# Expert loop of an MoE step: half of the token tiles summed in PSUM by a one-hot product instead of scattered and read back

## The chip, the cores and the metric

The kernel runs on one core of one Trainium2 chip. The metric is device microseconds of one launch; all arithmetic is in 32-bit floats. "DVE" is VectorE, "ACT" ScalarE, "POOL" GpSimd, "PE" TensorE, "SP" the engine that issues most DMAs.

## The reference, cut to what matters

One decoder layer over 512 prompt tokens and 8 x 4 sample tokens (D = 1024). The change is all in its last part, the mixture of experts:

```
scores = sigmoid(h @ w_router)                     # 128 experts
idx    = top_k(scores + b_router, 8)
gate   = scores[idx] / sum(scores[idx]) * 2.5
for each expert e, for each of its tokens t:
    routed[t] += gate * ((silu(h[t] @ w_e1[e]) * (h[t] @ w_e3[e])) @ w_e2[e])
shared = (silu(h @ w_s1) * (h @ w_s3)) @ w_s2
y = layer_norm(ALPHA * h + shared + routed)
```

Every expert has three matrices of 1 MB (w_e1 and w_e3 are 1024 x 256, w_e2 is 256 x 1024), 403 MB in all. There are 512 + 32 = 544 tokens with 8 experts each, so 4352 (token, expert) rows of 1024 floats, 4 KB each.

## The kernel before, in words

The tokens stand in five tiles (TILES, L44): four of 128 prompt tokens, and one of 40 rows with the 32 sample tokens. The stages before the experts (projections, recurrence, attention, merge, first norm, router) end at about 825 us; nothing in them changes but the last few microseconds. The normed rows h are written to HBM (`h_rows`), and for every tile the table `info` holds, for each token and expert, the token's number, the number of its output row (8 x token + rank of the expert, `rank`, L2308 to L2312) and its gate weight.

The expert loop then runs over 64 pairs of experts (NP = 64), each with 64 slots per expert (SLOTS), so 128 slots a pair. One more round would follow if an expert had more tokens. Each engine has its own copy of the loop and they meet by semaphores. For pair n:

- SP (`load`, L1829): when PE has finished the gate/up products of pair n (s_gu) it issues the four loads of w_e1 and w_e3 of pair n+2 into the same buffers, and when PE has finished the output products of pair n (s_y) the two loads of w_e2. There are buffers for two pairs.
- PE (L2081 on): gate and up products together, 16 of 512 columns, two experts side by side in the 128 columns of the array (L2088; the trace shows each 32-bit matmul as two instructions, so 32); the transposes of the next pair's gathered rows (`turn`, L2032) into two banks; the transposes of this pair's hidden rows (L2096); `find_slots` for pair n+2 (L2026), a product with a one-hot that finds token, output row and weight for each slot; the output products (L2106) into two banks, one for each half of the 1024 columns.
- ACT: silu of the gate half (L2205), the copy of the turned rows to SBUF (L2172, two copies), the right half of the output times the gate weight (L2209).
- DVE: the one-hot of pair n+2 (L2238), the hidden product (L2380), the copy of the turned hidden rows (L2382), slot numbers to `m.index` and `gates` (`slots_out`, L2244, L2245), the left half of the output times the gate weight (L2386).
- POOL: an indirect DMA that gathers the rows of h of pair n+2 (L1921) and one that scatters pair n's 128 x 1024 output to `routed_rows` in HBM (L1937). Slots without a token carry a number past the bounds and move nothing.

The shared expert is computed in pieces. Its hidden layer has two column blocks and three thirds of the tokens, six groups of 32 PE instructions (L1977): three before the loop (EARLY_GROUPS), three at the ends of pairs 8, 10 and 12 (`shared_late`). Its down projection and ALPHA * h are `base(t, h)`: ten pieces at the ends of pairs 16 to 25 (L1997, L2000), for five tiles and two halves, each copied by DVE from bank 7 to `res` (L2405).

After the loop SP reads back all 8 output rows of each token in three lots (low 4 ranks, middle 2, high 2; `ranks`, L1849), PE loads `res` into PSUM (`summed`, L2020) and adds the rank rows by products with a folding matrix (`fold`, L2011), tile by tile for four tiles, then the sample tile (L2140). ACT and DVE finish one tile after another with the second norm, and SP stores it.

Of the kernel before, what the change touches and what calls it, by code (L numbers as in the profile page):

```python
# [13 lines left out]
P = 128  # L14
# [86 lines left out]
        "final_rows")  # L101
# [1283 lines left out]
def prefetch_expert(sp, m, io, e):  # L1385
    load_w13(sp, m, io, e, e, m.sem(f"expert_w13_{e // 2}"))
    load_w2(sp, m, io, e, e, m.sem(f"expert_w2_{e // 2}"))


def merge_programs(m, io):  # L1390
# [202 lines left out]
    def vector(dve):  # L1593
# [117 lines left out]
O_GATES = O_OH + 2 * NTT * P  # L1711
assert O_GATES + 4 <= ARENA
# [18 lines left out]
O_LOW = ((O_HT, O_HT + PART), (O_WEXP[0], O_WEXP[0] + PART), (O_WEXP[1], O_WEXP[1] + PART),  # L1731
         (O_WEXP[0] + 2 * PART, O_WEXP[1] + 2 * PART))
O_MID = tuple((O_WEXP[x] + y * PART, O_WEXP[x] + y * PART + D) for x in (2, 3) for y in (0, 1))
O_HIGH = tuple((o, o + D) for o in (O_WEXP[2] + 2 * PART, O_WEXP[3] + 2 * PART, O_XG, O_XTE))
# [7 lines left out]
EARLY_GROUPS = ((0, 0, 3), (0, 1, 7), (0, 2, 6))  # L1742


def mix_programs(m, io):

# [18 lines left out]
    hid, sil, hidT, gates = m.at(O_HE, DE), m.at(O_SE, DE), m.at(O_HTE, 2, P), m.at(O_GATES, 4)  # L1765
# [15 lines left out]
    s_yv, s_ya = sem("output_scaled_vector"), sem("output_scaled_scalar")  # L1781
    s_w13 = [sem(f"expert_w13_{v}") for v in range(2)]
# [14 lines left out]
    p_slot, p_turn, p_gu, p_ht, p_y = m.ps[0], m.ps[1:3], m.ps[3], m.ps[4], m.ps[5:7]  # L1797
# [6 lines left out]
    def final_bank(i, h):  # L1804
        return m.ps[2 * (i % 4) + h]
# [5 lines left out]
    def sync(sp):  # L1811
# [13 lines left out]
        sp.wait_ge(s_oh, 1)  # L1825
# [65 lines left out]
    def gpsimd(pool):  # L1891
# [50 lines left out]
    def tensor(pe):  # L1942
# [38 lines left out]
        def shared(x, g):  # L1981
            j, third, bank = EARLY_GROUPS[g]
            mm = shared_half(x, j, third * THIRD, O_HT, bank)
            if x == 1:
                mm.then_inc(s_sh, 1 + g // 2)

        def shared_late(i):
            pe.wait_ge(s_sa, i + 3)
            shared_half(0, 1, i * THIRD, O_HT - 4 * THIRD, 7)
            shared_half(1, 1, i * THIRD, O_HT - 4 * THIRD, 7).then_inc(s_sh, 1)  # L1990

        def base(t, h):
# [558 lines left out]
```

## Time and profile before

| | us |
|---|---|
| three timed runs | 1941.35, 1945.43, 1945.58 (median 1945.43) |
| the profiled execution | 1941.7 |
| its span, first to last instruction | 1939.9 |
| PE / weight loads / DVE / ACT / POOL busy | 1777.5 / 1051.4 / 603.8 / 392.7 / 366.2 |
| data moved | 529.82 MB |
| mean granted clock of TensorE | 0.966 |

The busy time of an engine counts instructions that overlap only once. Instructions of 32-bit matmuls appear as pairs. The profile's chain of waits follows, from the last instruction back, what released each step; it gives 55% of the span to PE and 36% to DMA, nearly all of the latter (35%) to the loads of the experts' weights.

### The profile page before, as it was taken

How to read it: one execution, taken by the hardware profiler on the slowest of the kernel's cores; microseconds unless marked ns; L12 is line 12 of the kernel's file. 1: busy time of each engine (PE TensorE's matmuls, PEld its weight loads, DVE VectorE, ACT ScalarE, POOL GpSimd, SP SyncE). 2: the span in 40 equal slices, each digit the busy share in tenths (PEclk: the TensorE clock that was granted, in tenths of full speed). 3: DMA queues.
4: the chain of work that ended last, by engine and by line, in shares of the span. 5: the costliest groups of instructions: out<-in, count | busy, mean ns of one | idle time of the engine just before them, and what ended most of it. 6: DMA issues, size and time to landing. Idle time of an engine off the chain costs nothing.

```text
span 1939.9 us, 29734 instructions
## 1 busy us (share of the span) xinstructions
PE 1777.5 (92%) x10770; PEld 1051.4 (54%) x10770; DVE 603.8 (31%) x1504; ACT 392.7 (20%) x928; POOL 366.2 (19%) x529
## 2 busy tenths in 40 slices
PE   7999999999999999997899999988888888888887
PEld 6857778888888874643444444433333333333332
DVE  1296756873234213521122112211111111111113
ACT  0114455551221002211111111111111111111112
POOL 1000001888882000011111111111111111111110
PEclk8999999999999999999999999989899899998999
DMA  4443221011424325589999999999999999999996
GB/s 122 141 133 120 87 66 50 3 36 53 137 80 134 87 61 207 223 335 421 421 419 413 417 413 412 419 407 400 412 397 410 409 411 404 407 399 416 399 406 238
DMA packets 162463, 529.82 MB, mean 273 GB/s; under 512 B 22173, under 2 KB 89039, under 8 KB 111821
## 3 DMA queue, kind: packets, MB, share of 16 engines
q1 hardware_dynamic: 140601, 486.24, 63.7%
q0 software_dynamic: 20640, 41.23, 5.7%
q10 hardware_dynamic: 1148, 1.34, 0.2%
q8 instruction: 49, 0.80, 0.2%
q14 instruction: 25, 0.20, 0.0%
HBM read 520.29 MB, written 41.42 MB: 290 GB/s over the span
## 4 chain that ended last, share of the span: by engine, by line
PE 55%; DMA 36%; DVE 3%; SPq 2%; issue 2%; ACT 1%; DVEq 1%; ACTq 0%; POOLq 0%
DMA arena<-in_w_e 35%; PE bank L2088 14%; PE bank L1460 9%; PE bank L522 5%; PE bank L1467 5%; PE bank L558 4%; PE bank L1218 4%; PE bank L1951 3%; SPq L1376 2%; PE bank L547 1%; PE bank L2011 1%; PE bank L2106 1%; PE bank L1977 1%; DVEq L1326 1%; DVE arena L932 1%
## 5 line engine op out<-in xcount | busy, mean ns | idle before, releaser
L2088 PE MATMUL bank<-arena 128*64 128x512 f32 x2048 | 505.1, 651 | 122.5 <-DMA arena<-in_w_e 121.2
L2088 PEld LDWEIGHTS bank<-arena 128*64 128x64 f32 x2048 | 157.6, 149 | 459.7 <-issue 458.0
L2106 PE MATMUL bank<-arena 128*64 128x512 f32 x1024 | 233.9, 599 | 0.0
L1921 POOL DMA_INDIRECT arena<-h_rows,index x66 | 66.9, 1013 | 777.8 <-DVE index L2245 721.1
L2380 DVE TENSOR_TENSOR arena<-bank,arena 128x256 f32<-128x256 f32 x64 | 27.2, 425 | 551.6 <-ACT arena L2205 551.6
L1460 PE MATMUL bank<-arena 128*128 128x276 f32 x768 | 182.6, 396 | 0.0
L1460 PEld LDWEIGHTS bank<-arena 128*128 128x128 f32 x768 | 146.0, 190 | 32.0
L2205 ACT ACTIVATE arena<-bank 128x256 f32<-128x256 f32 x64 | 24.7, 386 | 607.2 <-PE bank L2088 607.2
L2106 PEld LDWEIGHTS bank<-arena 128*64 128x64 f32 x1024 | 67.9, 137 | 110.8 <-issue 109.6
L1218 PE MATMUL bank<-arena 64*64 64x64 f32 (+2 forms) x2816 | 116.6, 237 | 8.5 <-DVE arena L1324 3.4
L1218 PEld LDWEIGHTS bank<-arena 64*64 64x64 f32 x2816 | 103.8, 135 | 13.8 <-DVE arena L1324 4.8
L2386 DVE TENSOR_SCALAR arena<-bank,arena 128x512 f32<-128x512 f32 x64 | 48.1, 751 | 200.1 <-PE bank L2106 200.1
L558 PE MATMUL bank<-arena 128*128 128x276 f32 x448 | 110.3, 400 | 0.0
L1937 POOL DMA_INDIRECT routed_rows<-arena,index x64 | 64.6, 1009 | 183.6 <-DVE arena L2386 88.0
L2209 ACT ACTIVATE arena<-bank,arena 128x512 f32<-128x512 f32 x64 | 44.0, 688 | 258.3 <-PE bank L2106 258.3
L558 PEld LDWEIGHTS bank<-arena 128*128 128x128 f32 x448 | 83.7, 190 | 22.3 <-issue 5.2
L522 PE MATMUL bank<-arena 128*128 128x276 f32 x384 | 92.4, 406 | 1.3 <-ACTq L758 1.3
L1467 PE MATMUL bank<-arena 128*128 128x276 f32 x384 | 93.5, 396 | 0.0
L2032 PEld LDWEIGHTS bank<-ident,arena 128*128 128x128 f32 x520 | 63.0, 194 | 52.2 <-issue 45.4
L2026 PE MATMUL bank<-arena 128*128 (+1 forms) x660 | 83.9, 256 | 1.5 <-DVE arena L2238 1.5
L522 PEld LDWEIGHTS bank<-arena 128*128 128x128 f32 x384 | 75.0, 196 | 18.7 <-ACTq L758 1.6
L2172 ACT ACTIVATE arena<-bank 128x512 f32<-128x512 f32 x130 | 70.5, 595 | 61.9 <-PE bank L2032 61.9
(344 smaller groups left out, 1850.9 us busy)
## 6 DMA issues: line engine op xcount, KB each, us to landing
arena<-in_w_e SPq DMA_DIRECT2D x384, 1024.0 KB, 14.5
arena<-in_w_in SPq DMA_DIRECT2D x50, 512.0 KB, 4.1
arena<-routed_rows SPq DMA_DIRECT2D x9, 1024.0 KB, 17.3
arena<-routed_rows SPq DMA_DIRECT2D x16, 512.0 KB, 14.8
arena<-in_w_mem_kv SPq DMA_DIRECT2D x4, 1024.0 KB, 5.9
arena<-in_cache_mem_k SPq DMA_DIRECT2D x8, 512.0 KB, 4.6
arena<-in_cache_mem_v SPq DMA_DIRECT2D x8, 512.0 KB, 5.4
arena<-in_w_out SPq DMA_DIRECT2D x2, 2048.0 KB, 12.2
```

Of the source, the lines that this page charges most:

```text
L522: mm = pe.matmul(m.ps[2 * u + h][:, 0:HALF], wbuf[:, u, k, :], xT[:, k, h * HALF:(h + 1) * HALF], start=(k == 0), stop=(k == KD - 1))
L558: mm = pe.matmul(m.ps[h][:, 0:HALF], wbuf[:, s % 2, k, :], xT[:, k, h * HALF:(h + 1) * HALF], start=(k == 0), stop=(k == KD - 1))
L1218: mm = pe.matmul(out[r], w[r], x[r], **flags)
L1460: mm = pe.matmul(m.ps[4 * u + h][:, 0:HALF], gw[u][:, k, :], xT[:, k, halves[h]], start=(k == 0), stop=(k == KD - 1))
L1467: mm = pe.matmul(m.ps[4 * u + 2 + h][:, 0:HALF], ow[u][:, k, :], order[x][2][:, k, halves[h]], start=(k == 0), stop=(k == KW - 1))
L1921: pool.indirect_dma_start(xg[:, v, :], None, io["h_rows"][:, :], bass.IndirectOffsetOnAxis(ap=m.index[:, w, 0:1], axis=0), bounds_check=NT ...
L1937: pool.indirect_dma_start(io["routed_rows"][:, :], bass.IndirectOffsetOnAxis(ap=m.index[:, u, 1:2], axis=0), yg[:, u % 2, :], None, bounds ...
L2026: mm = pe.matmul(p_slot[:, 0:6], onehot[:, v, i].rearrange("p e s -> p (e s)"), info[:, i, ds(2 * n, 2), :].rearrange("p e x -> p (e x)"), ...
L2032: mm = pe.transpose(p_turn[c // 4][:, (c % 4) * P:(c % 4 + 1) * P], xg[:, v, c::KD], m.ident[:, :])
L2088: mm = pe.matmul(p_gu[t * S:(t + 1) * S, :], xt[:, v, c, t * S:(t + 1) * S], w13[2 * v + t][:, :, c, :], start=(c == 0), stop=(c == KD - 1))
L2106: mm = pe.matmul(p_y[h][t * S:(t + 1) * S, :], hidT[:, j, t * S:(t + 1) * S], w2[2 * v + t][:, j, h * 512:(h + 1) * 512], start=(j == 0), ...
L2172: last = act.activation(xt[:, v, 4 * x:4 * x + 4, :], p_turn[x][:, :].rearrange("p (c s) -> p c s", c=4), ACT.Copy)
```

## The change: what it does

- SUMMED = 2: the output rows of the tokens in tiles 0 and 1 (256 prompt tokens) are no longer scattered. Their output-row number in `info` is set to 0, which ends past the bounds, so that the scatter skips them. Instead DVE makes for each pair a one-hot matrix `spread` (128 slots x 256 tokens) by comparing each slot's token number with `token`, and PE multiplies it with the pair's weighted output `yg` (`spread_rows`: two products of 512 columns for each tile, with all 128 columns of the array) and sums in four PSUM banks (4 to 7) over the whole loop. The product for pair n is made inside pair n+1, tile 0 ahead of the output products, tile 1 between their halves.
- With four banks taken by the sums, the other four hold everything else. The turned rows have one bank (two halves, each waiting for ACT's copy; `find_slots` stands between them), the output products one bank (left half, then right half after DVE's scaling of the left), the hidden rows turned share the bank of the slots (a wait on s_idx comes ahead of them), and the pieces of the shared expert use the bank of the gate/up products: `shared_late` and `base` make PE wait for DVE's use of it before it goes on.
- Gate products (16 of 256 columns) run before up products (16 of 256 columns), each with a semaphore, and SP reloads w_e1 after the first and w_e3 after the second.
- Two instead of three groups of the shared hidden layer are computed before the loop, four (pairs 6, 8, 10, 12) in it. `base` of tiles 0 and 1 goes straight to the sums in PSUM (`shared_rows`), without a copy.
- After the loop only tiles 2 and 3 are read back and folded. Tiles 0 and 1 end with the spread product of the last pair.

The diff, cut to its core:

```diff
-        sp.wait_ge(s_oh, 1)
+        for v in range(2):
+            sp.wait_ge(s_in[v], 16)
         sp.dma_start(w2s, io["w_s2"][0].rearrange("(k p) n -> p k n", p=P)).then_inc(sem("shared_down_loaded"), 16)
 
         count = rounds(sp)
 
         def load(r, done, v, e):
+            sp.wait_ge(s_gate, NP * r + done + 1)
+            for t in range(2):
+                load_w1(sp, m, io, e + t, 2 * v + t, 0, s_w1[v][0])
             sp.wait_ge(s_gu, NP * r + done + 1)
             for t in range(2):
-                load_w13(sp, m, io, e + t, 2 * v + t, s_w13[v])
-            sp.wait_ge(s_y, NP * r + done + 1)
+                load_w1(sp, m, io, e + t, 2 * v + t, 1, s_w1[v][1])
+            sp.wait_ge(s_y1, NP * r + done + 1)
             for t in range(2):
...
                              routed[t0:t0 + HD, first:first + n, :].rearrange("t (x k) d -> t x (k d)", x=2)).then_inc(s[i], 16)
 
-        def low(i):
-            ranks(i, O_LOW, 0, 4, s_low)
-
-        def high(i):
-            ranks(i, O_HIGH, 6, 2, s_high)
-
-        sp.wait_ge(s_base, 2 * NTT + 17)
+        sp.wait_ge(s_base, BASE_DONE)
         sp.wait_ge(s_out[1], (16 * NP // 2) * count)
-        low(0)
-        sp.wait_ge(s_xt, NP * count)
-        low(1)
-        low(2)
+        ranks(2, O_LOW, 0, 4, s_low)
+        sp.wait_ge(s_xt, 2 * NP * count)
+        ranks(3, O_LOW, 0, 4, s_low)
         sp.wait_ge(s_out[0], (16 * NP // 2) * count + 16)
-        low(3)
-        sp.wait_ge(s_gu, NP * count)
-        for i in range(NTT - 1):
+        for i in (2, 3):
             ranks(i, O_MID, 4, 2, s_mid)
         sp.wait_ge(s_out[1], (16 * NP // 2) * count + 16)
-        high(0)
-        high(1)
-        sp.wait_ge(s_in[1], (16 * NP // 2) * count + 16)
-        high(2)
-        sp.wait_ge(s_xt, NP * count + 1)
-        high(3)
+        for i in (2, 3):
+            ranks(i, O_HIGH, 6, 2, s_high)
...
 
         def shared_late(i):
-            pe.wait_ge(s_sa, i + 3)
-            shared_half(0, 1, i * THIRD, O_HT - 4 * THIRD, 7)
-            shared_half(1, 1, i * THIRD, O_HT - 4 * THIRD, 7).then_inc(s_sh, 1)
+
+
+            j, x = (0, 2) if i == 0 else (1, i - 1)
+            pe.wait_ge(s_sa, 2 + i)
+            shared_half(0, j, x * THIRD, O_HT, 2)
+            shared_half(1, j, x * THIRD, O_HT, 2).then_inc(s_sh, 1)
+            pe.wait_ge(s_sa, 3 + i)
+
+        def shared_rows(t, h):
+
+            for j in range(2):
+                pe.matmul(final_bank(t, h)[:, :], sact[:, j, t * P:(t + 1) * P], w2s[:, j, h * 512:(h + 1) * 512],
+                          start=False, stop=False)
+            for k in range(4):
+                mm = pe.matmul(final_bank(t, h)[:, k * P:(k + 1) * P], hT[:, 4 * h + k, t * P:(t + 1) * P], alpha,
+                               start=False, stop=False)
+            mm.then_inc(s_bp, 1)
 
         def base(t, h):
 
...
+            pe.wait_ge(s_base, 17 + 2 * (t - SUMMED) + h + 1)
+
+        def spread_rows(v, t, first=False, last=False):
+
+
+            for h in range(2):
+                mm = pe.matmul(final_bank(t, h)[:, :], spread[:, v, t, :], yg[:, v, h * 512:(h + 1) * 512], start=first,
+                               stop=last)
+            return mm
 
         def fold(i, place, n, s):
...
 
-        def turn(v):
-            for c in range(KD):
-                mm = pe.transpose(p_turn[c // 4][:, (c % 4) * P:(c % 4 + 1) * P], xg[:, v, c::KD], m.ident[:, :])
+        def turn(v, x):
+
+            for c in range(4 * x, 4 * x + 4):
...
         pe.wait_ge(s_rc, NTT)
-        shared(0, 2)
-        shared(1, 2)
+        pe.wait_ge(s_yv, 1)
+        for t in range(SUMMED):
+            spread_rows(1, t, first=True)
         count = rounds(pe)
         pe.wait_ge(s_in[0], 16)
-        turn(0)
-        pe.wait_ge(s_sa, 1)
-        pe.wait_ge(sem("shared_down_loaded"), 16)
...
         pe.sem_inc(s_bp, 16)
 
         with pe.Fori(0, count) as r:
             with pe.Fori(0, NP // 2) as i:
                 for v in range(2):
                     n = 2 * i + v
-                    pe.wait_ge(s_w13[v], (64 * NP // 2) * r + 64 * i + 64)
-                    pe.wait_ge(s_xt, NP * r + n + 1)
-                    for c in range(KD):
-                        for t in range(2):
-                            mm = pe.matmul(p_gu[t * S:(t + 1) * S, :], xt[:, v, c, t * S:(t + 1) * S],
-                                           w13[2 * v + t][:, :, c, :], start=(c == 0), stop=(c == KD - 1))
-                    mm.then_inc(s_gu, 1)
+                    pe.wait_ge(s_xt, 2 * NP * r + 2 * n + 2)
+                    for x in range(2):
+                        pe.wait_ge(s_w1[v][x], (32 * NP // 2) * r + 32 * i + 32)
+                        for c in range(KD):
+                            for t in range(2):
+                                mm = pe.matmul(p_gu[t * S:(t + 1) * S, x * DE:(x + 1) * DE], xt[:, v, c, t * S:(t + 1) * S],
+                                               w13[2 * v + t][:, x, c, :], start=(c == 0), stop=(c == KD - 1))
+                        mm.then_inc((s_gate, s_gu)[x], 1)
 
                     pe.wait_ge(s_in[1 - v], (16 * NP // 2) * r + 16 * i + 16 * v + 16)
-                    turn(1 - v)
+                    turn(1 - v, 0)
+                    pe.wait_ge(s_hc, NP * r + n + 1)
+                    find_slots(NP * r + n + AHEAD, n + AHEAD, v)
+                    pe.wait_ge(s_xt, 2 * NP * r + 2 * n + 3)
+                    turn(1 - v, 1)
                     pe.wait_ge(s_hid, NP * r + n + 1)
+                    pe.wait_ge(s_idx, NP * r + n + AHEAD + 2)
                     for j in range(2):
                         mm = pe.transpose(p_ht[:, j * P:(j + 1) * P], hid[:, j::2], m.ident[:, :])
                     mm.then_inc(s_ht, 1)
-                    find_slots(NP * r + n + AHEAD, n + AHEAD, v)
-                    pe.wait_ge(s_w2[v], (32 * NP // 2) * r + 32 * i + 32)
-                    pe.wait_ge(s_hc, NP * r + n + 1)
                     pe.wait_ge(s_yv, NP * r + n + 1)
                     pe.wait_ge(s_ya, NP * r + n + 1)
-                    for j in range(2):
-                        for h in range(2):
+                    spread_rows(1 - v, 0)
+                    pe.wait_ge(s_w2[v], (32 * NP // 2) * r + 32 * i + 32)
+                    pe.wait_ge(s_hc, NP * r + n + 2)
+                    for h in range(2):
+                        if h == 1:
+                            spread_rows(1 - v, 1)
+                            pe.wait_ge(s_yv, NP * r + n + 2)
+                        for j in range(2):
                             for t in range(2):
-                                mm = pe.matmul(p_y[h][t * S:(t + 1) * S, :], hidT[:, j, t * S:(t + 1) * S],
+                                mm = pe.matmul(p_y[t * S:(t + 1) * S, :], hidT[:, j, t * S:(t + 1) * S],
                                                w2[2 * v + t][:, j, h * 512:(h + 1) * 512], start=(j == 0), stop=(j == 1))
-                    mm.then_inc(s_y, 1)
+                        mm.then_inc((s_y, s_y1)[h], 1)
                     with pe.If((NP // 2) * r + i < 13):
                         if v == 0:
-                            with pe.If(i < 7):
-                                with pe.If(i > 3):
-                                    shared_late(i)
+                            for g in range(4):
+                                with pe.If(i < 4 + g):
+                                    with pe.If(i > 2 + g):
+                                        shared_late(g)
                         with pe.If(i > 7):
-                            pe.wait_ge(s_base, 2 * i + (v + 1))
+                            pe.wait_ge(sem("shared_down_loaded"), 16)
+                            pe.wait_ge(s_base, 17)
                             for t in range(NTT):
                                 with pe.If(i < 9 + t):
                                     with pe.If(i > 7 + t):
-                                        base(t, v)
-
-        pe.wait_ge(s_idx, NP * count + 3)
-        pe.wait_ge(s_xt, NP * count + 1)
-        pe.wait_ge(s_hc, NP * count)
+                                        (shared_rows if t < SUMMED else base)(t, v)
+
         pe.wait_ge(s_yv, NP * count + 1)
         pe.wait_ge(s_ya, NP * count + 1)
-        pe.wait_ge(s_base, 2 * NTT + 17)
-        for i in range(NTT - 1):
+        for t in range(SUMMED):
+            spread_rows(1, t, last=True).then_inc(s_all, 1)
+        pe.wait_ge(s_idx, NP * count + 3)
+        pe.wait_ge(s_xt, 2 * NP * count + 2)
+        pe.wait_ge(s_hc, NP * count + 1)
+        pe.wait_ge(s_base, BASE_DONE)
+        for i in (2, 3):
             summed(i)
-        for i in range(NTT - 1):
+        for i in (2, 3):
             fold(i, O_LOW, 2, s_low)
-        for i in range(NTT - 1):
+        for i in (2, 3):
...
-            act.wait_ge(s_t, g + 3)
             for x in range(2):
-                last = act.activation(xt[:, v, 4 * x:4 * x + 4, :], p_turn[x][:, :].rearrange("p (c s) -> p c s", c=4), ACT.Copy)
-            last.then_inc(s_xt, 1)
+                act.wait_ge(s_t, 2 * g + 5 + x)
+                act.activation(xt[:, v, 4 * x:4 * x + 4, :], p_turn[:, :].rearrange("p (c s) -> p c s", c=4), ACT.Copy)\
...
                 last = dve.tensor_scalar(m.index[rows, w, :], p_slot[rows, 3 * t:3 * t + 2], FAR, None, ALU.add)
             last.then_inc(s_idx, 1)
 
         def shared_product(g, j, cols, bank):
             dve.wait_ge(s_ss, g + 1)
-            dve.tensor_tensor(sact[:, j, cols], m.ps[bank][:, THIRD:2 * THIRD], ssil[:, g % 2, :], ALU.mult)\
-               .then_inc(s_sa, 5 if g == 2 else 1)
+            dve.tensor_tensor(sact[:, j, cols], m.ps[bank][:, THIRD:2 * THIRD], ssil[:, g, :], ALU.mult).then_inc(s_sa, 1)
...
                     with dve.If((NP // 4) * r + i < (7 if u < 2 else 6)):
                         if u == 0:
                             with dve.If(i < 4):
                                 with dve.If(i > 1):
-                                    dve.wait_ge(s_ss, 2 * i + 1)
+                                    dve.wait_ge(s_ss, 2 * i)
                                     dve.tensor_tensor(m.arena[:, ds(2 * THIRD * i + (O_SACT + NT - 4 * THIRD), THIRD)],
-                                                      m.ps[7][:, THIRD:2 * THIRD], ssil[:, 1, :], ALU.mult).then_inc(s_sa, 1)
+                                                      p_gu[:, THIRD:2 * THIRD], ssil[:, 0, :], ALU.mult).then_inc(s_sa, 1)
                                 with dve.If(i > 2):
                                     shared_samples()
                         if u == 2:
                             with dve.If(i < 3):
-                                with dve.If(i > 1):
-                                    dve.wait_ge(s_ss, 6)
-                                    dve.tensor_tensor(sact[:, 1, third(1)], m.ps[7][:, THIRD:2 * THIRD], ssil[:, 0, :], ALU.mult)\
-                                       .then_inc(s_sa, 1)
```

## Rows read from the trace of the kernel before

**Rows 1.** The span in 40 slices of 48.5 us: granted clock and GB/s.

```profile
PEclk8999999999999999999999999989899899998999
GB/s 122 141 133 120 87 66 50 3 36 53 137 80 134 87 61 207 223 335 421 421 419 413 417 413 412 419 407 400 412 397 410 409 411 404 407 399 416 399 406 238
```

**Rows 2.** Windows: pairs 2-26, pairs 27-62, the rest; columns as in the first line.

```profile
core 0: us, PE busy (x) PEld busy (x) DVE busy (x) ACT busy (x) POOL busy (x), PEclk, DMA share, GB/s
851.39:1266.51 415.12, 380.31 (x1918) 177.69 (x1915) 81.05 (x226) 55.63 (x104) 51.54 (x51) 0.98 1.01 417
1266.51:1874.27 607.76, 521.22 (x2449) 219.81 (x2449) 100.74 (x288) 77.71 (x144) 72.73 (x72) 0.92 0.99 405
```

**Rows 3.** Waits in the loop: us in total, times, longest.

```profile
PE bank L2088 <- DMA arena<-in_w_e: 121.2, 50, 5.2
```

**Rows 4.** Timeline of PE, first pair: start, us, what, [idle before].

```profile
825.28 7.09 PE L2088 MATMUL bank<-arena 128*64 128x512 f32 x32 [1.17 <-ACT arena L2172]
832.30 1.16 PE L2032 MATMUL bank<-ident,arena 128*128 128x128 f32 x8
833.32 0.50 PE L2096 MATMUL bank<-ident,arena 128*128 128x128 f32 x2
833.67 1.27 PE L2026 MATMUL bank<-arena 128*128 x10
834.87 3.65 PE L2106 MATMUL bank<-arena 128*64 128x512 f32 x16
838.36 7.04 PE L2088 MATMUL bank<-arena 128*64 128x512 f32 x32
```

**Rows 5.** Timeline of PE, a late pair that waits for its weights.

```profile
1657.17 8.78 PE L2088 MATMUL bank<-arena 128*64 128x512 f32 x32 [4.45 <-DMA arena<-in_w_e]
```

**Rows 6.** DMA queue of gathers and scatters, 825.28 to 1887.5: packets, MB, share.

```profile
q0 software_dynamic: 18144, 34.96, 8.6%
```

**Rows 7.** Groups by shape, whole span: busy us, mean ns, idle before.

```profile
L1951 PE MATMUL bank<-arena 128*128 128x512 f32 x128 | 55.8, 593 | 0.0
L1951 PEld LDWEIGHTS bank<-arena 128*128 128x128 f32 x128 | 24.1, 191 | 28.2 <-issue 28.2
L1479 PE MATMUL bank<-arena,heads 128*128 128x256 f32 x32 | 7.6, 379 | 0.0
L596 PE MATMUL bank<-arena 128*32 128x256 f32 x64 | 5.1, 391 | 0.0
```

**Rows 8.** Timeline of DVE, first pair: the last slot numbers written.

```profile
835.29 0.15 DVE L2245 TENSOR_SCALAR index<-bank 64x2 uint32<-64x2 f32 x1
```

**Rows 9.** Timeline of PE, a group of the shared hidden layer and what follows.

```profile
964.40 5.25 PE L1977 MATMUL bank<-arena 128*128 x32
969.58 0.65 PE L2088 MATMUL bank<-arena 128*64 128x512 f32 x2
```

**Rows 10.** Timeline of PE, a piece of `base` and what follows.

```profile
1197.95 1.99 PE L1997 MATMUL bank<-arena 128*128 128x512 f32 x4
1199.77 1.05 PE L2000 MATMUL bank<-arena 128*128 128x128 f32 x8
1200.75 7.09 PE L2088 MATMUL bank<-arena 128*64 128x512 f32 x32
```

**Rows 11.** Timeline of DVE: use of a shared group (earlier pair), copy of a `base` piece.

```profile
1002.07 0.35 DVE L2401 TENSOR_TENSOR arena<-bank,arena 128x184 f32<-128x184 f32 x1 [4.78 <-ACT arena L2219]
...
1200.98 0.69 DVE L2405 COPY arena<-bank 128x512 f32 x1 [2.16 <-PE bank L2000]
```

**Rows 12.** Timeline of PE and ACT after the loop.

```profile
1888.55 7.11 PE L2020 MATMUL bank<-arena,ident 128*128 128x512 f32 x16 [1.05 <-DVE arena L2386]
1895.58 24.49 PE L2011 MATMUL bank<-arena 128*64 128x512 f32 x112
...
1918.17 0.60 ACT L2226 ACTIVATE arena<-bank 128x512 f32<-128x512 f32 x1 [28.42 <-PE bank L2011]
...
1931.84 0.57 ACT L2226 ACTIVATE arena<-bank 32x512 f32<-32x512 f32 x1
```

More of the change, by code:

```diff
@@ L1368, with load_w1 @@
 assert O_MERGED + KD * NT <= O_EXT
-def load_w13(sp, m, io, e, buf, sem):
+def load_w1(sp, m, io, e, buf, x, sem):
     w = m.at(O_WEXP[buf], 3, 2 * D)
-    for x, name in enumerate(("w_e1", "w_e3")):
-        src = io[name][0][ds(e, 1)].rearrange("e (p c) n -> p (e c n)", c=KD)
-        sp.dma_start(w[:, x, :], src).then_inc(sem, 16)
+    src = io[("w_e1", "w_e3")[x]][0][ds(e, 1)].rearrange("e (p c) n -> p (e c n)", c=KD)
+    sp.dma_start(w[:, x, :], src).then_inc(sem, 16)
 def load_w2(sp, m, io, e, buf, sem):
@@ L1385, in prefetch_expert @@
 def prefetch_expert(sp, m, io, e):
-    load_w13(sp, m, io, e, e, m.sem(f"expert_w13_{e // 2}"))
+    for x in range(2):
+        load_w1(sp, m, io, e, e, x, m.sem(f"expert_{('gate', 'up')[x]}_{e // 2}"))
     load_w2(sp, m, io, e, e, m.sem(f"expert_w2_{e // 2}"))
@@ L1730 @@
 PART = 2 * D
[L1731 to L1734, printed above, removed]
+SUMMED = 2
+O_LOW = {2: (O_HT, O_HT + PART), 3: (O_WEXP[0], O_WEXP[1])}
+O_MID = {2 + y: (O_WEXP[y] + PART, O_WEXP[y] + PART + D) for y in (0, 1)}
+O_HIGH = {2 + y: (O_WEXP[2 + y], O_WEXP[2 + y] + D) for y in (0, 1)}
+BASE_DONE = 17 + 2 * (NTT - SUMMED)
 O_SPART = O_W2S
@@ L1741 @@
 NP = NE // 2
-EARLY_GROUPS = ((0, 0, 3), (0, 1, 7), (0, 2, 6))
+EARLY_GROUPS = ((0, 0, 3), (0, 1, 2))
+O_TOKEN = O_REST + NTT * 8
+O_SPREADH = O_TOKEN + SUMMED * P
+assert O_SPREADH + 2 * SUMMED * P <= O_MERGED
 def mix_programs(m, io):
@@ L1764, in mix_programs @@
     xt, onehot = m.at(O_XTE, 2, KD, P), m.at(O_OH, 2, NTT, 2, SLOTS)
-    hid, sil, hidT, gates = m.at(O_HE, DE), m.at(O_SE, DE), m.at(O_HTE, 2, P), m.at(O_GATES, 4)
+    hid, sil, hidT, found = m.at(O_HE, DE), m.at(O_SE, DE), m.at(O_HTE, 2, P), m.at(O_GATES, 4, 3)
+    token, spread = m.at(O_TOKEN, SUMMED * P), m.at(O_SPREADH, 2, SUMMED, P)
     weights = [m.at(o, 3, 2 * D) for o in O_WEXP]
@@ L1780, in mix_programs @@
     s_ht, s_hc, s_y = sem("hidden_turned"), sem("hidden_copied"), sem("pair_output")
-    s_yv, s_ya = sem("output_scaled_vector"), sem("output_scaled_scalar")
-    s_w13 = [sem(f"expert_w13_{v}") for v in range(2)]
+    s_yv, s_ya, s_y1 = sem("output_scaled_vector"), sem("output_scaled_scalar"), sem("pair_output_right")
+    s_w1 = [[sem(f"expert_{name}_{v}") for name in ("gate", "up")] for v in range(2)]
+    s_gate = sem("pair_gate_products")
     s_w2 = [sem(f"expert_w2_{v}") for v in range(2)]
@@ L2063, in tensor @@
         pe.matmul(m.ps[5][:, NE:2 * NE], m.ones[:, :], picked[:, 4, :], start=False, stop=True).then_inc(s_pos, 1)
+        shared(1, 0)
         pe.wait_ge(s_mean, NTT)
-        pe.wait_ge(s_rc, NTT - 1)
         find_slots(0, 0, 0)
@@ L2070, in tensor @@
         pe.wait_ge(s_rc, NTT)
-        shared(0, 2)
-        shared(1, 2)
+        pe.wait_ge(s_yv, 1)
+        for t in range(SUMMED):
+            spread_rows(1, t, first=True)
         count = rounds(pe)
         pe.wait_ge(s_in[0], 16)
-        turn(0)
-        pe.wait_ge(s_sa, 1)
-        pe.wait_ge(sem("shared_down_loaded"), 16)
+        turn(0, 0)
+        pe.wait_ge(s_xt, 1)
+        turn(0, 1)
+        pe.wait_ge(s_sa, 2)
         pe.sem_inc(s_bp, 16)
@@ L2190, in shared_gate @@
             act.wait_ge(s_sh, g + 1)
-            act.activation(ssil[:, g % 2, :], m.ps[bank][:, 0:THIRD], ACT.Silu).then_inc(s_ss, 1 + g // 2)
+            act.activation(ssil[:, g, :], m.ps[bank][:, 0:THIRD], ACT.Silu).then_inc(s_ss, 1)
         shared_gate(0, 3)
         act.sem_inc(s_ya, 1)
+        shared_gate(1, 2)
         copy_turned(0, 0)
-        shared_gate(1, 7)
-        act.wait_ge(s_sa, 1)
-        shared_gate(2, 6)
         count = rounds(act)
@@ L2243, in slots_out @@
                 rows = slice(t * S, (t + 1) * S)
-                dve.tensor_copy(gates[rows, w:w + 1], p_slot[rows, 3 * t + 2:3 * t + 3])
+                dve.tensor_copy(found[rows, w, :], p_slot[rows, 3 * t:3 * t + 3])
                 last = dve.tensor_scalar(m.index[rows, w, :], p_slot[rows, 3 * t:3 * t + 2], FAR, None, ALU.add)
@@ L2321, in vector @@
             dve.tensor_scalar(info[:, i, 0:NE, 0], m.ones[:, :], m.row[:, i:i + 1], -FAR, ALU.mult, ALU.add)
+        for i in range(SUMMED):
+            dve.memset(info[:, i, 0:NE, 1], 0.0)
         dve.wait_ge(sem("score_zeroed"), 1)
@@ L2357, in vector @@
         shared_product(0, 0, third(0), 3)
-        shared_product(1, 0, third(1), 7)
-        shared_product(2, 0, third(2), 6)
+        for x in range(2 * SUMMED):
+            dve.tensor_scalar(token[:, x * S:(x + 1) * S], m.slot[:, 0:S], x * S - FAR, None, ALU.add)
+        dve.memset(spread[:, 1], 0.0)
+        dve.memset(yg[:, 1, :], 0.0).then_inc(s_yv, 1)
+        shared_product(1, 0, third(1), 2)
         def shared_samples():
```

68 lines of the change are left out of this document (37 added, 31 removed).

## The prediction

> **What bounds the kernel now.** I read the slices of the page first: from the 19th slice to the end of the loop the DMA moves 397 to 421 GB/s without a gap, and in the same stretch the granted clock, at full level before, is below it again and again [rows 1]. The windows over the loop say the same in larger pieces: DMA share 1.01 and 0.99, while PE is busy 380 of 415 us and 521 of 608 us [rows 2]. PE's waits name the weights of the experts: 121.2 us in 50 waits [rows 3]. So the loop runs at the pace of the DMA. The timeline shows what PE would need by itself. The first pair, whose weights were already there, takes 838.36 - 825.28 = 13.08 us from one gate/up product to the next: 7.02 for these, 1.02 turned rows, 0.35 hidden rows, 1.20 slots, 3.49 outputs [rows 4]. A late pair costs 607.76 / 36 = 16.88 us [rows 2], so 3.8 us a pair look free. Part of that is not seen as waiting: after an idle stretch of 4.45 us the gate/up products take 8.78 instead of 7.09 us [rows 5], since the clock has dropped from 2.4 to 1.2 GHz for their beginning.
>
> The question is therefore whether what is added to PE fits in 3.8 us a pair, and what becomes of PE work that is hidden by the DMA today.
>
> **The change part by part.**
>
> Scatter. The gather and scatter queue moved 34.96 MB in 8.6% of the loop's 1062 us, 91 us, or 2.6 us per MB [rows 6]. Of 4352 output rows 2048 (256 tokens x 8) are no longer written: 8.4 MB, 22 us, 0.34 us a pair. The DMA alone could then turn a pair round in 16.88 - 0.34 = 16.54 us. Reading w_e1 again 3.5 us earlier in the pair gives the queue a longer lead, but it is never empty today, so this gives nothing while the DMA is the bound and is not needed when PE is.
>
> Spread products. Four products of 128 x 128 by 512 columns are eight instructions a pair. L1951 has this shape: 55.8 / 128 = 0.436 us each with no idle before them [rows 7], so 3.49 us a pair. The two experts of a pair share the array in the other products; here all 128 columns are used by one product and nothing runs beside it. Going from 64-column to 128-column products and back costs a little: a `base` piece takes 1.82 us for four such instructions instead of 1.74 [rows 10]. I take 0.2 us for the two additional changes a pair (bounds 0 and 0.4).
>
> Gate before up. The same columns in 32 steps of 256 instead of 16 of 512. At half of today's step it would be the same 7.0 us; by L1479 (0.2375 us each, the ends of its short groups included) 7.6; by L596, four tiles of 32 columns side by side, 5.1 / 16 = 0.32 a step, 10.2 us [rows 7]. The two neighbours with the fewest tiles are nearer to this case: I take +0.2 us, bounds 0 and +3.2.
>
> One bank for turned rows. ACT's copy of the first half lies beside the slots' 1.20 us, so the turns cost 1.02 as now. New is that the hidden rows wait until DVE has read the slots: the last slot number is written at 835.44, 1.77 us after `find_slots` began [rows 4, 8], while PE needs 1.20 + 0.51 = 1.71 us for slots and second half. With the semaphore about 0.2 us (bounds 0 and 0.6). Behind that wait stand the hidden rows, the spread product and all outputs of the pair. The single output bank waits for DVE's scaling of the left half, under 1 us, with the 1.8 us of the spread product of tile 1 beside it: nothing; if that cover were gone, 0.9 us a pair. DVE makes `spread` (256 columns) ahead of its copy of the hidden rows, beside PE's wait and the first spread product: nothing.
>
> Sum for a pair: 13.08 + 3.49 + 0.2 + 0.2 + 0.2 = 17.17 us of PE. That is above the DMA's 16.54, so PE becomes the bound, by 0.6 us.
>
> Shared expert. With PE as the bound, everything that PE does between pairs is in full in the time. A group of the hidden layer takes 969.58 - 964.40 = 5.18 us [rows 9]; now PE also waits for ACT's silu and DVE's product (DVE's alone is 0.35 us [rows 11]), about 0.9 us. Four groups: 24.4 us. A `base` piece takes 1200.75 - 1197.95 = 2.80 us [rows 10]; six of the ten also wait for DVE's copy, 0.69 us and its two hand-overs [rows 11], 0.9 us: 28.0 + 5.4 = 33.4 us. Together 58 us, of which most lay under the DMA before.
>
> Before the loop. One group (5.2 us) less, a first spread product with zeros (3.5 us) and waits for DVE's memsets and for two copies in turn: no change, bounds -2 and +2.
>
> Loop: 64 x 17.17 + 58 = 1157 us from 825.3, so to 1982, where it ended at 1887.5 before.
>
> After the loop. Before, 52.4 us: outputs scaled (1.06), `summed` 7.03, then 104 instructions of folding to the first finished tile, 1918.0 - 1895.6 = 22.4 us, 0.216 each; from there four tiles of ACT and DVE at 3.42 and 8.1 for the last [rows 12]. After: 1.1 + 3.5 (spread product of the last pair) + 3.5 (`summed` of two tiles) + 56 x 0.216 = 12.1 puts tile 2 at 20.3; tiles 0 and 1 are finished by ACT and DVE beside this; tile 3 at 23.8, the sample tile at about 27.4, the end at 35.5. The reads are 8 MB less and most of them are issued during the last two pairs. Gain: 17 us.
>
> Sum in the profile's own terms: 1982 + 35.5 = 2017.7, and 1.8 us around the span: 2020 us. The profiled execution took 1941.7, the median of the runs 1945.4; so +78 against the one and +74 against the other, 4% slower.
>
> A rule of the Trainium skill weighed. L1951's weight loads take 0.191 us each and yet its matmuls follow at 0.436 us with idle 0.0 [rows 7]: the loads lie under the running matmuls although both use all 128 rows. "TensorE: Matmul & The Clock Gate", Part 3, "What overlaps and what doesn't", of the Trainium skill says that weight loads run beside matmuls in flight only when the row group differs. By that rule the eight spread products and the 16 additional gate/up steps would each show their load; the trace disagrees, and I follow it.
>
> **The rivals.**
>
> A. The DMA stays the bound. For it: 3.8 us a pair look free and the spread products alone are 3.49. Then the time is today's less 22 us of scatter and 17 us of tail: 1903. It decides as soon as a pair needs less than 16.5 us of PE and the shared expert's work stays under the loads. Against it: 13.08 + 3.49 is 16.57 before any change of shape or wait, and the pairs with shared work are above the DMA's pace in any case.
>
> B. A pair needs only the bare 16.6 us: no loss in changes of shape, 256-column steps or the index wait. Then 64 x 16.6 + 55 + 825.3 + 35.5 + 1.8 = 1980. Possible, as each of the three terms has 0 as its lower bound.
>
> C. The hand-overs inside the pair cost more than I give them: with four banks PE waits on ACT, DVE, DVE and ACT in turn, each with a hand-over, say 0.9 us a pair at one of them uncovered. 64 x 0.9 on top: 2078. Against it: each has other PE work beside it.
>
> D. The loads are exposed: 8 x 0.19 + 16 x 0.15 = 3.9 us a pair by the durations of today's loads, 2270. Against it speaks the idle 0.0 of L1951.
>
> **How the numbers follow.** Forecast 0.72, A 0.05, B 0.12, C 0.10, D 0.01. The range takes in B and most of C: 1975 to 2070. Its own range, with the bounds of the three small terms (-0.4 to +0.6 us a pair), is 1990 to 2058. Faster or slower by over 0.3% (5.8 us) is about what can be told from no change. Faster: A, 0.05. The same would need 16.0 us a pair with the shared work exposed, 0.02. Slower: 0.93.
>
> **What would show it.** In the changed kernel's profile PE should hardly wait for the weights in the loop (under 10 us, now 121), the granted clock should be 1.0 throughout, the DMA share should fall below 1 (to some 0.95, less in the pairs with shared work), and the pairs without shared work should be 17.2 us apart. The tail from the last output product should be 35 us. I am wrong if PE still waits for weights in most pairs, if the pairs are below 16.6 us apart, or if the timeline shows PE idle for DVE or ACT inside a pair by more than 0.5 us.

## The result, and the profile after

| | before | after |
|---|---|---|
| median of the timed runs, us | 1945.51 (1941.35 to 1948.12) | 2032.03 (2026.61 to 2032.61) |
| span of the profiled execution | 1939.9 | 2029.9 |
| PE busy | 1777.5 (92%) | 1965.5 (97%) |
| data moved, MB | 529.82 | 513.07 |
| mean granted clock | 0.966 | 0.994 |

The ratio is 1.0447, 95% interval 1.0425 to 1.0469. The forecast was 2020 us, range 1975 to 2070.

The windows over pairs 2 to 26 and 27 to 62 of the changed kernel, beside [rows 2]:

```profile
core 0: us, PE busy (x) PEld busy (x) DVE busy (x) ACT busy (x) POOL busy (x), PEclk, DMA share, GB/s
862.18:1365.18 503.00, 480.77 (x2950) 275.26 (x2948) 86.35 (x246) 57.96 (x104) 50.51 (x50) 0.99 0.85 335
1365.18:1977.35 612.17, 610.86 (x3891) 332.13 (x3888) 113.48 (x324) 81.58 (x144) 72.74 (x72) 1.00 0.98 392
```

The second window is 36 pairs without shared work: 17.00 us each against 16.88 before, PE busy 610.9 of 612.2 us at the full clock, and the DMA at 392 instead of 405 GB/s. The first is 25 pairs with nearly all the shared work: 503 us against 415. There the loss sits: 88 us of the 90 between the two profiled spans. The late pairs lose 4, pairs 0 and 1 lose 10, and what follows pair 62 gives 13 back.

PE's waits in the loop (us in total, times, longest) answer [rows 3]. No wait for weights is left:

```profile
PE bank L2117 <- issue: 16.6, 7, 2.9
PE bank L2117 <- DVE arena L2446: 5.1, 3, 1.9
PE bank L2117 <- DVE arena L2434: 1.7, 1, 1.7
PE bank L2117 <- ACT arena L2213: 0.8, 1, 0.8
```

One pair on PE, beside [rows 4] (start, us, what):

```profile
1433.64 6.64 PE L2117 MATMUL bank<-arena 128*64 128x256 f32 x60
1440.22 0.71 PE L2059 MATMUL bank<-ident,arena 128*128 128x128 f32 x4
1440.76 1.18 PE L2052 MATMUL bank<-arena 128*128 x10
1441.80 0.67 PE L2059 MATMUL bank<-ident,arena 128*128 128x128 f32 x4
1442.50 0.50 PE L2130 MATMUL bank<-ident,arena 128*128 128x128 f32 x2
1442.84 1.89 PE L2026 MATMUL bank<-arena 128*128 128x512 f32 x4
1444.66 1.94 PE L2143 MATMUL bank<-arena 128*64 128x512 f32 x8
1446.53 1.99 PE L2026 MATMUL bank<-arena 128*128 128x512 f32 x4
1448.44 1.94 PE L2143 MATMUL bank<-arena 128*64 128x512 f32 x8
1450.21 0.60 PE L2117 MATMUL bank<-arena 128*64 128x256 f32 x4
```

From 1442.84 to 1450.21 us stand the two spread products and the outputs, 7.37 us where the outputs alone took 3.49. The wait for the slot numbers shows between 1441.80 and 1442.50: 0.70 us for the second half of the turned rows, which alone takes 0.5.

A `base` piece of the changed kernel, on PE and then on DVE, beside [rows 10, 11]:

```profile
1231.34 1.98 PE L2014 MATMUL bank<-arena 128*128 128x512 f32 x4
1233.16 1.05 PE L2017 MATMUL bank<-arena 128*128 128x128 f32 x8
1236.46 0.87 PE L2117 MATMUL bank<-arena 128*64 128x256 f32 x6 [2.25 <-issue]
...
1234.39 0.69 DVE L2446 COPY arena<-bank 128x512 f32 x1 [5.96 <-PE bank L2017]
```

PE works for 2.9 us and stands idle for 2.25. DVE has ended its copy at 1235.08, and PE begins only 1.38 us later. The prediction did not have this delay.

It did not have a fall of the clock either. The granted clock falls to half for about 3.4 us behind three of the ten gaps of this kind (2.88, 2.08 and 2.65 us, ahead of pairs 7, 11 and 22). The first of the three (columns as above):

```profile
956.20:959.40 3.20, 3.20 (x18) 2.29 (x16) 0.00 (x0) 0.00 (x0) 0.00 (x0) 0.50 0.00 0
```

Pair 7, which has no shared work, takes 18.74 us for it instead of 17.06, so each fall costs 1.7 us.

After the loop (PE; ACT's first operation on tiles 0, 2 and the samples), beside [rows 12]:

```profile
1995.41 3.68 PE L2026 MATMUL bank<-arena 128*128 128x512 f32 x8 [0.88 <-ACT arena L2248]
1998.92 3.60 PE L2046 MATMUL bank<-arena,ident 128*128 128x512 f32 x8
2002.45 13.96 PE L2037 MATMUL bank<-arena 128*64 128x512 f32 x64
...
1997.40 0.60 ACT L2260 ACTIVATE arena<-bank 128x512 f32<-128x512 f32 x1 [0.62 <-PE bank L2026]
...
2014.73 0.60 ACT L2260 ACTIVATE arena<-bank 128x512 f32<-128x512 f32 x1 [9.15 <-PE bank L2037]
...
2021.82 0.59 ACT L2260 ACTIVATE arena<-bank 32x512 f32<-32x512 f32 x1 [0.36 <-PE bank L2181]
```

The last output product ended at 1994.5. Tile 2 is ready 20.2 us later, the sample tile 27.3, the end 35.4.

### The profile page after: what moved, and what is told of

It reads as the page before. It is cut to its first block, busy times and chain, and to the rows that moved or that the text cites. A ratio compares the mean times of both kernels' runs of the same rounds, so it can differ in the third digit from the quotient of the medians.

```text
span 2029.9 us, 35028 instructions
## 1 busy us (share of the span) xinstructions
PE 1965.5 (97%) x13274; PEld 1264.7 (62%) x13274; DVE 623.3 (31%) x1568; ACT 400.1 (20%) x928; POOL 366.1 (18%) x529
## 2 busy tenths in 40 slices
DMA packets 160736, 513.07 MB, mean 253 GB/s; under 512 B 24029, under 2 KB 90895, under 8 KB 110605
## 4 chain that ended last, share of the span: by engine, by line
PE 92%; DVE 3%; issue 2%; ACT 1%; DVEq 1%; ACTq 0%
PE bank L2117 22%; PE bank L2026 12%; PE bank L2143 12%; PE bank L1460 9%; PE bank L522 5%; PE bank L1467 4%; PE bank L558 4%; PE bank L1218 4%; PE bank L2059 4%; PE bank L2052 3%; PE bank L1953 3%; PE bank L2130 2%; PE bank L1979 1%; PE bank L547 1%; PE bank L2037 1%
## 5 line engine op out<-in xcount | busy, mean ns | idle before, releaser
L2117 PE MATMUL bank<-arena 128*64 128x256 f32 x4096 | 458.8, 382 | 24.2 <-issue 16.6
L2117 PEld LDWEIGHTS bank<-arena 128*64 128x64 f32 x4096 | 303.5, 138 | 188.5 <-issue 56.2
L2026 PE MATMUL bank<-arena 128*128 128x512 f32 x528 | 255.1, 605 | 1.1 <-ACT arena L2248 0.9
L2143 PE MATMUL bank<-arena 128*64 128x512 f32 x1024 | 247.9, 605 | 0.0
L2143 PEld LDWEIGHTS bank<-arena 128*64 128x64 f32 x1024 | 62.1, 136 | 170.2 <-issue 170.2
L1460 PEld LDWEIGHTS bank<-arena 128*128 128x128 f32 x768 | 145.7, 190 | 32.4
L2026 PEld LDWEIGHTS bank<-arena 128*128 128x128 f32 x528 | 90.5, 191 | 118.5 <-issue 118.5
L558 PEld LDWEIGHTS bank<-arena 128*128 128x128 f32 x448 | 83.5, 190 | 22.5 <-issue 5.2
L2213 ACT ACTIVATE arena<-bank 128x512 f32<-128x512 f32 x130 | 77.6, 597 | 81.2 <-PE bank L2059 81.2
L2059 PE MATMUL bank<-ident,arena 128*128 128x128 f32 x520 | 89.7, 295 | 0.7 <-ACT arena L2213 0.7
```

The source lines that it names most:

```text
L558: mm = pe.matmul(m.ps[h][:, 0:HALF], wbuf[:, s % 2, k, :], xT[:, k, h * HALF:(h + 1) * HALF], start=(k == 0), stop=(k == KD - 1))
L1460: mm = pe.matmul(m.ps[4 * u + h][:, 0:HALF], gw[u][:, k, :], xT[:, k, halves[h]], start=(k == 0), stop=(k == KD - 1))
L2026: mm = pe.matmul(final_bank(t, h)[:, :], spread[:, v, t, :], yg[:, v, h * 512:(h + 1) * 512], start=first, stop=last)
L2059: mm = pe.transpose(p_turn[:, (c % 4) * P:(c % 4 + 1) * P], xg[:, v, c::KD], m.ident[:, :])
L2117: mm = pe.matmul(p_gu[t * S:(t + 1) * S, x * DE:(x + 1) * DE], xt[:, v, c, t * S:(t + 1) * S], w13[2 * v + t][:, x, c, :], start=(c == 0), ...
L2143: mm = pe.matmul(p_y[t * S:(t + 1) * S, :], hidT[:, j, t * S:(t + 1) * S], w2[2 * v + t][:, j, h * 512:(h + 1) * 512], start=(j == 0), sto ...
```

## The experiments

The theory: PE has become the bound, by the spread products; the saved DMA work is worth nothing; and the shared pieces, once hidden under the loads, stand in the time in full, with a wait behind the ten that use the gate/up bank. All ratios below are to the kernel before, with 95% intervals.

**All rows scattered again (e1).** The output-row numbers of tiles 0 and 1 are made as before:

```diff
-            if i >= SUMMED:
-                dve.tensor_tensor_scan(rank, ...)
+            dve.tensor_tensor_scan(rank, ...)
...
-        for i in range(SUMMED):
-            dve.memset(info[:, i, 0:NE, 1], 0.0)
```

> The changed kernel, but the output rows of tiles 0 and 1 are scattered again as well as summed (8.4 MB more written; nobody reads them). Theory, PE sets the pace: pairs without shared work stay 17.0 us apart and the time stays at 2032 (2028 to 2036), only the DMA share of the last 38 pairs rises from 0.98 to about 1.0. Rival, the loop is still tied to the DMA: 0.34 us a pair comes back, about 2053.

Measured: 2030.42 us, ratio 1.0440 (1.0422 to 1.0458). Pairs 27 to 62:

```profile
1368.90:1981.10 612.20, 610.90 (x3890) 332.19 (x3888) 113.43 (x324) 81.70 (x144) 72.90 (x72) 1.00 1.00 399
```

The pairs stay 17.0 us apart, and the 8.4 MB only fill the queue (share 1.00 for 0.98, 399 GB/s for 392). What the change takes from the DMA buys nothing in the loop. A share of 1.00 doesn't show by itself that the DMA sets the pace: here it stands beside a PE that is busy 610.9 of 612.2 us.

**No spread products in the loop (e2).** The kernel leaves out the experts' part of the outputs of tiles 0 and 1, but for the last pair's.

```diff
-                    spread_rows(1 - v, 0)
...
-                            spread_rows(1 - v, 1)
```

> The changed kernel without the spread products in the loop (the sums of tiles 0 and 1 are left out but for the last pair). Theory: a pair needs about 17.0 - 3.7 + 0.9 = 14.2 us of PE, less than the loads; PE waits for weights again in most pairs, pairs 27 to 62 stand 16.5 us apart (16.88 before, less 0.34 for the rows not scattered), the granted clock drops again at their beginning, and the time is 1920 to 1950, since the tail stays short and the shared pieces still stick out. Rival, something else than the spread products (256-column steps, waits of the single banks) made the pair long: over 2000.

Measured: 1939.6 us, ratio 0.9969 (0.9949 to 0.9989). So the spread products are worth 92 us of the 2032, and all else in the change together makes the kernel 4 to 6 us faster. One pair, from its turned hidden rows to the next gate products:

```profile
1407.58 0.51 PE L2130 MATMUL bank<-ident,arena 128*128 128x128 f32 x2
1408.60 1.94 PE L2141 MATMUL bank<-arena 128*64 128x512 f32 x8 [0.52 <-DVE arena L2423]
1411.39 1.94 PE L2141 MATMUL bank<-arena 128*64 128x512 f32 x8 [0.85 <-DVE arena L2425]
1413.16 3.19 PE L2117 MATMUL bank<-arena 128*64 128x256 f32 x28
```

Two waits for DVE come up that the spread products had covered, so a pair needs 14.9 us of PE and not the 14.2 expected. The spacing was expected wrongly too. Pairs 27 to 38 were 14.9 apart but for one, with nearly no waiting for loads, and only from about pair 40 on does it settle at 16.27 (mean of pairs 40 to 62). The reading is that the DMA had filled both sets of buffers while PE was the slower one in the pairs with shared work, and that PE lives on this lead: at 16.27 - 14.9 = 1.4 us a pair, 13 pairs use up some 18 us, little more than the loads of one pair. The time fell in the expected range although the late pairs were shorter than expected.

**Gate before up alone, on the kernel before (e3).** SP's reload of w_e1 and w_e3 also waits for each by itself, as in the change.

```diff
+        for x in range(2):
+            pe.wait_ge(s_w1[v][x], ...)
             for c in range(KD):
-                mm = pe.matmul(p_gu[...], xt[...], w13[2 * v + t][:, :, c, :], ...)
+                mm = pe.matmul(p_gu[..., x * DE:(x + 1) * DE], xt[...], w13[2 * v + t][:, x, c, :], ...)
+            mm.then_inc((s_gate, s_gu)[x], 1)
```

> The kernel before with one part of the change alone: gate products of 256 columns, then up products, each releasing its own weight buffers to SP. Theory: the DMA is never without work there (share 0.99 to 1.01), so an earlier release is worth nothing: within 0.3% of the kernel before. Rival, the longer queue lets the next pair's weights land sooner: up to 3.5 us less waiting in each of some pairs, 1900 to 1930.

Measured: 1942.95 us, ratio 0.9988 (0.9971 to 1.0005): no change that can be told. PE's undisturbed pairs are 13.1 us apart as before, so the steps of 256 columns cost nothing either.

**Shared pieces in the output bank (e4).**

```diff
-            bank = p_gu[0:n, :]
+            bank = p_y[0:n, :]
...
-            pe.wait_ge(s_base, 17 + 2 * (t - SUMMED) + h + 1)
...
+                                        if t >= SUMMED:
+                                            pe.wait_ge(s_ya, NP * r + n + 2)
```

and in the same way for `shared_late`.

> The changed kernel with the shared expert's pieces in the output bank instead of the gate/up bank: PE waits for ACT's scaling ahead of a piece (about 0.9 us) and no more behind it, where it now stands idle 2.1 to 3 us. Theory, the added 80 us of the shared work hold about 25 us of waits behind the pieces and the slow clock after them: 2008 to 2020. Rival, these gaps are the fetching of code at the first pass of a branch and have nothing to do with the wait: 2030 to 2036.

Measured: 2012.52 us, ratio 1.0353 (1.0335 to 1.0371), 19.5 less than the changed kernel. The wait now stands ahead of a piece (0.94 us for ACT), and the gate products follow it without a gap:

```profile
1222.78 1.98 PE L2013 MATMUL bank<-arena 128*128 128x512 f32 x4 [0.94 <-ACT arena L2249]
1224.60 1.05 PE L2016 MATMUL bank<-arena 128*128 128x128 f32 x8
1225.58 2.59 PE L2115 MATMUL bank<-arena 128*64 128x256 f32 x22
```

The ten waits together are 8.7 us instead of 21.3, and the clock doesn't fall behind any of them, which gives another 5.

**The wait behind the branches (e7).** The bank stays shared; only the place of the wait moves. It is now on a count (`s_read`) that DVE raises at the end of each pair:

```diff
-            pe.wait_ge(s_base, 17 + 2 * (t - SUMMED) + h + 1)
...
                     pe.wait_ge(s_xt, 2 * NP * r + 2 * n + 2)
+                    pe.wait_ge(s_read, NP * r + n + 1)
                     for x in range(2):
```

> The changed kernel with the same dependence (the bank must be read before the next gate product) but the wait placed behind the branches, once a pair ahead of the gate products, on a count that DVE raises at the end of each pair. Theory, in the gap of 2.25 us behind a base piece only 1.0 us is the hand-over to DVE (0.2), its copy (0.69) and the way back (0.1), and the rest is branches that PE can only work off after the wait: gaps of 1.0 to 1.3 us, and a time of 2014 to 2024. Rival, code fetch or a slow semaphore: gaps and time as in the changed kernel, 2030 to 2036.

Measured: 2020.06 us, ratio 1.0387 (1.0365 to 1.0409).

```profile
1226.57 1.98 PE L2014 MATMUL bank<-arena 128*128 128x512 f32 x4
1228.39 1.05 PE L2017 MATMUL bank<-arena 128*128 128x128 f32 x8
1230.41 1.95 PE L2117 MATMUL bank<-arena 128*64 128x256 f32 x16 [0.96 <-DVEq L2449]
```

The gap is 0.96 us for 2.25. The true dependence costs 1.0 us; the remaining 1.3 us belongs to what stood behind the waiting instruction in PE's program: the last `If` branches of the pair, which PE otherwise works off ahead, beside its matmuls. Nine of the ten gaps are 0.95 to 1.10 us now; one is 2.2, and the run doesn't show why.

The gaps of the changed kernel tell what a branch costs. Behind the four hidden groups they are 2.88, 2.48, 2.08 and 1.69 us, with 7, 5, 3 and 1 `If` still to come; behind the left halves of `base` 2.25, 1.79 and 1.41 us, with 4, 2 and none; behind the right halves, where the loop's end follows too, 2.65, 2.25 and 1.86 us. The longest and the two last of their kind:

```profile
955.44 3.07 PE L2117 MATMUL bank<-arena 128*64 128x256 f32 x16 [2.88 <-issue]
...
1083.33 1.05 PE L2117 MATMUL bank<-arena 128*64 128x256 f32 x7 [1.69 <-DVE arena L2434]
...
1326.34 1.95 PE L2117 MATMUL bank<-arena 128*64 128x256 f32 x16 [1.41 <-DVE arena L2446]
```

Two `If` are worth 0.4 us at every step, so by this the four behind the piece shown make 0.8 of its 1.3 us. Equal steps fit branches that are worked off one by one; one fetch of code would not give them. The other 0.5 us stands even where no `If` follows (1.41 against 0.96 us in e7), and what takes it is not shown.

**One tile instead of two (e5).** `SUMMED = 1`, three tiles folded at the end, and the two banks that come free used so:

```diff
-SUMMED = 2
+SUMMED = 1
...
-    p_slot, p_turn, p_gu, p_y = m.ps[0], m.ps[1], m.ps[2], m.ps[3]
+    p_slot, p_turn, p_gu, p_y, p_late = m.ps[0], m.ps[1], m.ps[2], (m.ps[3], m.ps[6]), m.ps[7]
...
-                        if h == 1:
-                            spread_rows(1 - v, 1)
-                            pe.wait_ge(s_yv, NP * r + n + 2)
```

> The changed kernel with one tile of tokens summed in PSUM instead of two (SUMMED = 1). Its two free banks give the output products two banks and the shared pieces a bank of their own, as in the kernel before. A pair then needs 17.0 - 1.8 = 15.2 us of PE, less than the 16.3 us at which the loads came in the run without spread products, and the waits of the shared pieces are gone. Theory: 26 pairs at 15.2 plus 49 us of shared work = 444 us, 38 pairs at 16.45 less the 20 us that the buffers hold ahead = 605, a tail of 40 after 825: 1910 to 1930, faster than both. Rival, a pair at the DMA's pace does not get ahead and every piece of shared work sticks out: 1935 to 1955.

Measured: 1915.2 us, ratio 0.9846 (0.9820 to 0.9872): faster than both kernels. The windows over pairs 2 to 26 and 27 to 62, and PE's wait for weights in the loop:

```profile
860.00:1284.00 424.00, 423.13 (x2851) 250.76 (x2848) 86.01 (x248) 58.01 (x104) 50.65 (x50) 1.00 1.00 400
1284.00:1854.50 570.50, 542.03 (x3748) 308.75 (x3746) 111.21 (x324) 81.68 (x144) 72.93 (x72) 1.00 1.01 419
```

```profile
PE bank L2123 <- DMA arena<-in_w_e: 27.6, 26, 1.5
```

PE is hardly idle in the first window (0.9 us) and the DMA's share is 1.00 and 1.01: the two are balanced. A pair needs 14.9 us of PE, the pace of the loads is 16.27, and from pair 27 to about 38 PE again lives on the lead. The run takes away one spread product and gives two banks back at once; of the 117 us to the changed kernel, e4 shows 19.5 for banks alone, and the rest is not divided.

**Spread products in 16-bit floats (e6, e8).** Both tiles are summed, with e4's banks. DVE splits each 32-bit value into a 16-bit float and a 16-bit rest; two such parts keep fewer digits than the 32-bit value, so by arithmetic this kernel's sums are less exact. The edit, cut to its core:

```diff
+            dve.tensor_copy(y_high, yg[:, v, :])
+            dve.drain()
+            dve.tensor_tensor(y_low, yg[:, v, :], y_high, ALU.subtract).then_inc(s_split, 1)
...
-                mm = pe.matmul(final_bank(t, h)[:, :], spread[:, v, t, :], yg[:, v, ...], start=first, stop=last)
+                for x, part in enumerate((y_high, y_low)):
+                    mm = pe.matmul(final_bank(t, h)[:, :], spread[:, v, t, :], part[...], ...)
```

> Two tiles summed, shared pieces in the output bank, and the spread products in 16-bit floats: DVE splits each pair's output into a high and a low half (two operations of 1024 columns a pair more on DVE), and PE multiplies both with the one-hot, so that a 512-column product is two instructions of one pass instead of two of two passes. Theory: PE needs 17.0 - 1.75 = 15.2 us a pair, the DMA 16.3: 1905 to 1930. Rival, DVE's two additional operations (together about 2 us) come between the one-hot and the hidden product and delay PE's turn of the hidden rows: pairs of over 17 us, 2010 or more.

Measured: 1932.88 us, ratio 0.9940 (0.9916 to 0.9963), slightly above the range. Pairs are 15.2 us apart and DVE's two operations disturb nothing. From about pair 42 on the loads set the pace again (16.2). What was lost was in the tail:

```profile
1898.95 3.19 PE L2033 MATMUL bank<-arena 128*128 128x512 bf16 x7 [10.96 <-DVE arena L2434]
```

> The 16-bit kernel (e6) with DVE's split of a pair's output at the end of that pair's body instead of at the start of the next. In e6 the split of the last pair stood behind DVE's wait for the last scatter, and PE was idle 11.0 us for it after the loop. Theory: these 11 us and the start (e6's first gate product came 3 us late) go, the pairs stay as they are: 1918 to 1926. Rival, the tail is set by the reads of routed_rows and not by PE, so that nothing moves: 1930 to 1935. By either theory it doesn't reach e5 (1915.2), since its pairs with shared work are 1.2 us longer.

Measured: 1923.26 us, ratio 0.9888 (0.9869 to 0.9907). The same wait is down to 2.91 us:

```profile
1893.78 3.44 PE L2033 MATMUL bank<-arena 128*128 128x512 bf16 x8 [2.91 <-DVE arena L2434]
```

The expected return of the start did not come: the first gate product is at 829.4 us (828.1 in e6, 825.9 in the changed kernel). It stays behind e5: pairs 2 to 26 take 441.8 us here against 424.2 there.

## Why the prediction was right, point by point

- **The bound.** That the DMA paced the kernel before and PE the one after: shown by the waits (121.2 us for weights, then none), by e1 (more DMA work, same time) and by e2.
- **The sum for a pair**, 17.17 us: measured 17.00. Gate and up 7.01 (predicted 7.2; no cost for 256 columns, e3), the wait for the slot numbers 0.2 as predicted, spread products and changes of shape 7.37 - 3.49 = 3.88 (predicted 3.69), the slots 1.04 for 1.20. Over 64 pairs this is 11 us less than forecast.
- **The clock** is at full level in the late pairs, but not throughout: it fell three times among the pairs with shared work. The DMA share is 0.98 in the late pairs (0.95 forecast) and 0.85 in those with shared work.
- **The shared expert's work** was the term mis-sized: 58 us forecast, about 80 measured (first gate product at 825.9, last output at 1994.5, less 64 x 17.00). A `base` piece with its wait takes 5.1 us for 3.7, a hidden group 7.7 (991.29 to 999.02) for 6.1. Ten waits of 0.9 us were priced, 9 us; they are 21.3 us in sum. The pieces themselves are about 52 us for 49. What was priced at nothing is the clock's three falls, 5 us, and a gap of 2.05 us behind pair 0, whose cause is not shown. The hand-over and the copy were right at 1.0 us, by e7; what stands behind the waiting instruction was not in the sum.
- **Luck.** The 22 us too little for the shared work and the 11 us too much for the pairs cancel in half. That is why the total is off by 12 us only.
- **The tail**: 35.4 us, forecast 35.5, tile 2 after 20.2 for 20.3.
- **The rivals.** A (the DMA stays the bound) was wrong, although the DMA could go faster than A says: without the spread products (e2) its pace is 16.27 us a pair and not 16.54. B and C are excluded by the spacing of 17.00; what C expected inside the pair came behind the shared pieces. D did not come: the four instructions of a spread product take 1.82 us, 0.08 more than four at the 0.436 us of [rows 7], and gate and up together 7.0 us, so there is no room for exposed weight loads of 0.19 us each. The rule of the Trainium skill ("TensorE: Matmul & The Clock Gate", Part 3, "What overlaps and what doesn't"), by which a weight load runs beside matmuls only if its row group differs, does not hold here.
- **The ranges.** The prediction's "own range" of 1990 to 2058 (-0.4 to +0.6 us a pair) does not follow from its bounds: added up, these give -0.6 to +3.6 us a pair, since the 3.2 us for the 256-column steps were left out of it. C's 2078 lies outside the 2070 that is said to take in most of C, and B is summed with 55 us of shared work where the forecast has 58. The 256-column steps cost nothing (e3), so none of this touched the outcome.

What is not shown: why the loads come at 16.27 us a pair in e2 and e5 where 16.54 was worked out from bytes. The rate there is 418 to 419 GB/s against 405 before. The number of rows written does not explain it alone: e5 writes 4.2 MB more than e2 at the same pace, and the kernel before moved 417 GB/s in pairs 2 to 26 with all rows written [rows 2]. Nor does the earlier release of w_e1: e3's late pairs have 404 GB/s. What is left is PE's own long waits, 121.2 us before and 18 to 28 in e2 and e5, and nothing here separates cause and effect in them.

## What to carry to other kernels

The idle time of an engine under another's bound is a budget, and it has to hold the whole of what is moved onto it, with everything that was hidden beside it before: here 3.8 us a pair looked enough for 3.5 us of products, and the loss came from the pairs that had other work. Half of the change (one tile, with two banks given back) fits the budget and is 1.5% faster than the kernel before, where the whole is 4.5% slower. On an engine that is the bound, put a wait as late as its dependence allows, behind the branches, and not in front of them.

## What the runs showed of the hardware that was not expected

A PE wait with four loop-dependent branches behind it cost 1.3 us more than with the branches ahead of it (2.25 against 0.96 us); each `If` more or less behind such a wait moved the gap by 0.2 us. A short idle gap can cost more than itself: behind three of ten gaps of 1.4 to 2.9 us the granted clock stood at half for 3.4 us, which took 1.7 us more each time. Two sets of weight buffers gave PE a lead that carried it for over ten pairs: 14.9 us a pair against a pace of the loads of 16.27, in e2 and in e5.
